# LayerNorm 1 in three column tiles, other halves for the wide matmuls, and the weight sums on one engine

**Profile.** One profiled execution on the slowest core, in us unless ns is written; L12 is line 12 of the kernel. 1 busy time (PEld: TensorE's weight loads), 2 busy tenths in 40 slices (PEclk: granted clock), 3 DMA queues, 4 the chain that ended last, 5 costly groups with the idle time before them and its releaser, 6 DMA issues.

```text
span 1612.7 us, 32250 instructions; the slowest of 8 cores (1604.5 to 1612.7 us)
## 1 busy us (share of the span) xinstructions
PE 1526.4 (95%) x12348; PEld 1153.5 (72%) x12348; DVE 936.8 (58%) x1291; ACT 512.8 (32%) x1029; POOL 326.7 (20%) x295
## 2 busy tenths in 40 slices
PE   4899999999979999899999999999999999999986
PEld 2466556887647688778677687786776877768876
DVE  0499999899646535662454544444444444441874
ACT  0011222432767612353023041150330411303566
POOL 2010000000021123402042140240421503200432
PEclk9999999999989999999999999999999999999988
DMA  9785774356399863525444746547447444682122
GB/s 131 117 143 101 149 150 118 96 119 116 65 156 166 160 140 88 130 53 105 79 79 79 131 80 105 105 83 127 79 82 128 80 82 77 136 153 53 47 90 78
DMA packets 78454, 171.72 MB, mean 106 GB/s; under 512 B 25264, under 2 KB 53328, under 8 KB 69088
## 3 DMA queue, kind: packets, MB, share of 16 engines
q0 software_dynamic: 38288, 114.53, 43.1%
q1 hardware_dynamic: 40016, 55.12, 13.3%
HBM read 260.78 MB, written 40.17 MB: 187 GB/s over the span
## 4 chain that ended last, share of the span: by engine, by line
PE 85%; DMA 6%; ACT 3%; issue 2%; DVE 2%; POOL 1%; DVEq 0%; ACTq 0%; POOLq 0%; SPq 0%
PE psum L1318 31%; PE psum L1397 24%; PE psum L675 23%; PE psum L1330 3%; DMA slots<-winP 3%; DMA vc<-cvP 3%; DVE acc L1597 1%; ACT cB L870 1%; DMA v<-vscr 1%; ACT acc L1547 1%; PE psum L1434 1%; PE psum L767 1%; PE psum L806 0%; POOL ln_Q L1228 0%; PE psum L773 0%
## 5 line engine op out<-in xcount | busy, mean ns | idle before, releaser
L1397 PE MATMUL psum<-hid,raw 128*128 128x344 bf16 x2688 | 393.3, 309 | 1.6 <-ACT hid L1517 1.6
L1397 PEld LDWEIGHTS psum<-hid,raw 128*128 128x128 bf16 x2688 | 262.9, 98 | 130.4 <-issue 1.9
L1005 DVE SCALAR_TENSOR_TENSOR cacc<-u_ext,pch_s,cacc 128x1062 f32<-128x1062 bf16 x210 | 264.4, 1314 | 1.0
L675 PE MATMUL psum<-xo_s,slots 128*128 128x344 bf16 (+2 forms) x1440 | 217.0, 313 | 5.5 <-DMA slots<-winP 5.5
L1683 DVE TENSOR_TENSOR acc<-psum,acc 128x344 f32<-128x344 f32 x240 | 123.9, 516 | 152.7 <-PE psum L1397 152.7
L675 PEld LDWEIGHTS psum<-xo_s,slots 128*128 128x128 bf16 x1440 | 141.4, 98 | 80.8 <-issue 6.2
L1506 ACT COPY tmp<-psum 128x516 f32<-128x516 f32 x72 | 42.0, 584 | 378.9 <-PE psum L1318 378.9
L1228 POOL TENSOR_TENSOR ln_Q<-ln_Q,tmp 128x516 f32<-128x516 f32 (+3 forms) x90 | 89.7, 996 | 183.7 <-ACT tmp L1541 99.3
L1266 POOL TENSOR_TENSOR raw<-raw 128x2048 bf16<-128x2048 bf16 x24 | 97.7, 4070 | 144.1 <-DVE X L1627 144.1
L525 POOL DMA_DIRECT2D slots<-winP x38 | 20.3, 546 | 386.6 <-PE psum L675 352.5
L1318 PE MATMUL psum<-oA,raw 128*128 128x258 bf16 x768 | 93.6, 273 | 3.3 <-ACT tmp L1497 3.2
(11 more groups left out here) (175 smaller groups left out, 2257.0 us busy)
## 6 DMA issues: line engine op xcount, KB each, us to landing
raw<-wupP POOLq DMA_DIRECT2D x32, 1024.0 KB, 8.3
raw<-wdnP POOLq DMA_DIRECT2D x28, 1024.0 KB, 8.2
slots<-winP POOLq DMA_DIRECT2D x38, 512.0 KB, 10.5
xr<-xTP SPq DMA_DIRECT2D x32, 258.0 KB, 3.6
wo<-woutP POOLq DMA_DIRECT2D x16, 512.0 KB, 21.8
ks<-ck SPq DMA_DIRECT2D x8, 1020.0 KB, 9.5
vs<-cv SPq DMA_DIRECT2D x8, 1020.0 KB, 13.4
xo_s<-xo POOLq DMA_DIRECT2D x8, 532.0 KB, 24.9
```

What stands on the lines that cost most here:

```text
L675: mm = pe.h.matmul(out, l, r, start=(i == 0), stop=(i == n - 1))
L1005: dve.h.scalar_tensor_tensor(out=o, in0=i_, scalar=pch[:, ch, j:j + 1], in1=o, op0=ALU.mult, op1=ALU.add).then_inc(*M.up("tap", ch, j))
L1397: mm = pe.h.matmul(ps(b, n), w[:, (1, 0, 3, 2)[2 * h2 + f2], j % 2, p, :], hid[(4 * blk + p) % 5][:, f2, t0:t0 + n], start=(k == 0), stop= ...
```

**Old kernel.**

| what | us |
|---|---|
| device time, median of 3 runs | 1618.88 |
| device time of the profiled execution | 1613.79 |
| span of its slowest core | 1612.7 |
| PE busy (95% of the span) | 1526.4 |
| DVE busy (58%) | 936.8 |
| ACT busy (32%) | 512.8 |
| POOL busy (20%) | 326.7 |
| attention and input projection, to the start of the output projection | 0 to 562 |
| output projection and LayerNorm 1 | 562 to about 693 |
| block 0 of the up-projection | about 693 to 750 |
| last block, after the last down-projection of block 6 | 1452.6 to 1612.7 |

**Computes.**

```python
def block_out(x, o_attn, c, w_out, ln1_g, ln1_b, w_up, w_down, ln2_g, ln2_b):
    mixed = jnp.concatenate([o_attn.astype(x.dtype).reshape(n, t, D_ATTN), c], axis=-1)
    z = jnp.einsum('nte,ed->ntd', mixed, w_out)
    h = layer_norm(DN_ALPHA * x + z, ln1_g, ln1_b)
    f = jnp.einsum('ntf,fd->ntd', jnp.square(jax.nn.relu(jnp.einsum('ntd,df->ntf', h, w_up))), w_down)
    return layer_norm(DN_ALPHA * h + f, ln2_g, ln2_b)
```

**Modification.** LayerNorm 1 and the output projection go by tiles of 516, 344 and 172 columns instead of two of 516; the second and third are projected in turns, the third four groups of features behind, and each of their products is one matmul into one bank. The residual rows (xr) are loaded by these tiles. Two steps of normalization follow each group instead of four. The last block goes by 392, 344, 184 and 112 columns. A wide product of 516 columns is split as 256 and 260, so that the result lies contiguously across two banks, and is read as one row of 516 columns; the rows of oA and cB are padded to 520 columns. GpSimd makes all three sums of the weights of a Strassen step, where VectorE made one (X52).

```diff
 HALF = 516
-TL = [(0, 516), (516, 264), (780, 144), (924, 108)]
+ROW = 520
+LT = [(0, 516), (516, 344), (860, 172)]
+TL = [(0, 392), (392, 344), (736, 184), (920, 112)]
...
+def xr_order():
+    order = [(0, dc) for dc in range(16)]
+    for st in range(20):
+        order += [(t, dc) for t, dc in ((1, st), (2, st - 4)) if 0 <= dc < 16]
+    return order
...
-    for t in range(2):
-        for dc in range(16):
-            steps.append(("out", t, dc))
-            xr_load()
-            if t == 1:
...
-                if dc == 0:
-                    steps.append(("stat", 0))
-                    todo += norm_order(0)
-                else:
-                    drain(4)
-    drain(99)
+    for dc in range(16):
+        steps.append(("out", 0, dc))
+        xr_load()
+    for st in range(20):
+        for t, dc in ((1, st), (2, st - 4)):
+            if 0 <= dc < 16:
+                steps.append(("out", t, dc))
+                xr_load()
...
+        if st == 0:
+            steps.append(("stat", 0))
+            todo += norm_order(0)
+        elif st == 17:
+            drain(99)
+            steps.append(("stat", 1))
+            todo += norm_order(1)
+        else:
+            drain(2)
     steps.append(("hsave", 0))
     for t in range(2):
         for i in range(8):
             p, fc = i // 2, i // 2 + 4 * (i % 2)
             steps.append(("up0", fc, t))
             if t == 0:
-                if i == 0:
-                    steps.append(("stat", 1))
-                    todo += norm_order(1)
-                drain(6)
+                if i == 1:
+                    drain(99)
+                    steps.append(("stat", 2))
+                    todo += norm_order(2)
+                drain(4)
...
-                for a in range(2):
-                    mm = pe.h.matmul(banks[bank + a][:, 0:HALF // 2], w, x[:, a * (HALF // 2):(a + 1) * (HALF // 2)],
-                                     start=(i == 0), stop=(i == n - 1))
+                pe.h.matmul(banks[bank][:, 256:512], w, x[:, 0:256], start=(i == 0), stop=(i == n - 1))
+                mm = pe.h.matmul(banks[bank + 1][:, 0:HALF - 256], w, x[:, 256:HALF], start=(i == 0), stop=(i == n - 1))
...
-                if x == 2:
...
+                if x == 0:
+                    ins = pool.h.tensor_tensor(out=X52[xs(s)], in0=r[:, 0:4:2, :], in1=r[:, 1:4:2, :], op=ALU.add)
+                elif x == 2:
+                    ins = pool.h.tensor_tensor(out=X1[xs(s)], in0=r[:, 1, :], in1=r[:, 2, :], op=ALU.add)
+                else:
+                    pool.wait_ge("ws", s, 0)
+                    ins = pool.h.tensor_tensor(out=r[:, 0:4:3, :], in0=r[:, 2:4, :], in1=r[:, 0:2, :], op=ALU.subtract)
+                ins.then_inc(*M.up("ws", s, x))
...
-            elif kind == "ws" and key[1] == 0:
...
-                dve.h.tensor_tensor(out=X52[xs(s)], in0=r[:, 0:4:2, :], in1=r[:, 1:4:2, :], op=ALU.add) \
-                    .then_inc(*M.up("wsV", s))
...
+                for f in range(2):
+                    x0, x1 = max(n0, f * HALF), min(n0 + n, (f + 1) * HALF)
+                    if x0 < x1:
+                        mm = narrow(banks[b][:, x0 - n0:x1 - n0],
+                                    [(w[:, (1, 0, 3, 2)[2 * f2 + c // 8], c % 8, :],
+                                      (oA if c < 8 else cB)[f][:, c % 8, x0 - f * HALF:x1 - f * HALF]) for c in range(16)])
```

More of the change, by code:

```diff
@@ L174, in xr_load @@
     def xr_load():
-        if xr_next[0] < 32:
+        if xr_next[0] < len(XRL):
             steps.append(("xr", xr_next[0]))
@@ L181, in drain @@
             steps.append(todo.pop(0))
-    for t in range(2):
-        for dc in range(16):
-            steps.append(("out", t, dc))
-            xr_load()
-            if t == 1:
[L188 to L191, removed]
-                if dc == 0:
-                    steps.append(("stat", 0))
-                    todo += norm_order(0)
-                else:
-                    drain(4)
-    drain(99)
+    for dc in range(16):
[6 more added lines that the diff above has]
+                xr_load()
+                if t == 2 and dc in (1, 3, 5, 13):
+                    steps.append(("wp", (1, 3, 5, 13).index(dc)))
+        if st == 0:
[7 more added lines that the diff above has]
+            drain(2)
     steps.append(("hsave", 0))
@@ L294, in back_banks @@
     for s in steps:
-        wide = s[0] in ("out", "up0") or (s[0] in ("up7", "dn7") and s[2] == 0)
-        if wide or s[0] == "stat" or s == ("statL", 0):
+        if s[0] == "up0" or s == ("stat", 0) or s[:2] == ("out", 0):
             bank[s] = (2 * (i % 3), 2)
             i += 1
-        elif s[0] in ("up7", "dn7"):
+        elif s[0] in ("out", "up7", "dn7"):
             bank[s] = (j % 6, 1)
@@ L404, in _build @@
     TMP = region(11392)
-    SM = region(8000)
+    SM = region(7744)
     assert cur[0] <= nc.sbuf_top, (cur[0], nc.sbuf_top)
@@ L430, in _build @@
     eps_c = small("eps_c", [128, 1], F32, 4)
-    assert so[0] <= SM + 8000, so[0] - SM
-    psum = nc.alloc_psum_tensor("psum", [128, 8, 512], F32).ap()
-    banks = [psum[:, i, :] for i in range(8)]
+    assert so[0] <= SM + 7744, so[0] - SM
+    psum = nc.alloc_psum_tensor("psum", [128, 8 * 512], F32).ap()
+    banks = [psum[:, i * 512:(i + 1) * 512] for i in range(8)]
     slots = at("slots", SL, [128, 6, 16, 128], BF16)
@@ L650, in xr_load @@
         if k >= 5:
-            sp.wait_ge("acc", "out", (k - 5) // 16, (k - 5) % 16)
-        sp.h.dma_start(out=xr[k % 5], in_=xTP_d[k // 16, k % 16]).then_inc(*M.up16("xr%d" % (k % 5), k))
+            sp.wait_ge("acc", "out", *XRL[k - 5])
+        t, dc = XRL[k]
+        t0, n = LT[t]
+        sp.h.dma_start(out=xr[k % 5][:, :n], in_=xTP_d[dc][:, t0:t0 + n]).then_inc(*M.up16("xr%d" % (k % 5), k))
     def sp_att(sp):
@@ L1183, in x_before, with two @@
         return U_STEPS[k - 2] if k >= 2 else None
[L1185 to L1190, removed]
+    def two(bank):
+        return psum[:, bank * 512 + 256:bank * 512 + 256 + HALF]
     def out_of(step):
         b, nb = BB[step]
-        if nb == 2:
-            return two(b), as_two
-        return ps(b, TL[step[2]][1]), lambda ap: ap
+        return two(b) if nb == 2 else ps(b, (LT if step[0] == "out" else TL)[step[1] if step[0] == "out" else step[2]][1])
     def temp_of(b, p, q):
@@ L1211, in stats_of @@
         if kind == "stat":
-            return ln1[t][0], ln1[t][1], tmp[3 + t], HALF
+            return ln1[t][0], ln1[t][1], tmp[3 + t % 2], LT[t][1]
         return ln2[t % 2][0], ln2[t % 2][1], tmp[4], TL[t][1]
     def stat_out(kind, t, i):
[L1217 to L1220, removed]
+        if (kind, t) == ("stat", 0):
+            return two(6 if i == 0 else BB[(kind, t)][0])
+        return ps(6 + i, stats_of(kind, t)[3])
     def pool_back(pool):
@@ L1243, in pool_back @@
                 if s < 4:
-                    pool.wait_ge("bk", "out", 1, (1, 3, 5, 13)[s])
+                    pool.wait_ge("bk", "out", 2, (1, 3, 5, 13)[s])
                 elif s < N_RING + 4:
@@ L1251, in pool_back @@
                 pool.h.dma_start(out=buf, in_=src.rearrange("p (q n) -> p q n", q=4)).then_inc(*M.up16(name, "w", s))
-            elif kind == "ws" and key[1] > 0:
+            elif kind == "ws":
                 s, x = key
@@ L1256, in pool_back @@
                 pool.wait_ge(name, "w", s)
-                if x == 2:
[L1258 to L1263, removed]
-                else:
-                    pool.wait_ge("wsV", s)
-                    pool.h.tensor_tensor(out=r[:, 0:4:3, :], in0=r[:, 2:4, :], in1=r[:, 0:2, :], op=ALU.subtract) \
-                        .then_inc(*M.up("wsP", s, 1))
+                if x_before(s) is None:
+                    pool.wait_ge("acc", "out", 2, 15)
+                else:
+                    pool.wait_ge(*w_done(x_before(s)))
+                if x == 0:
[6 more added lines that the diff above has]
+                ins.then_inc(*M.up("ws", s, x))
     def sp_back(sp):
@@ L1275, in sp_back @@
                 i, = key
-                sp.wait_ge("hT", i, 15)
+                sp.wait_ge("hT", 2 * i, 15)
+                sp.wait_ge("pad", 0)
                 sp.h.dma_start(out=hscr_d[i], in_=(cB[0] if i == 0 else oA[1]).rearrange("p c n -> p (c n)")) \
@@ L1316, in wide, with narrow @@
             for i, (w, x) in enumerate(terms):
-                for a in range(2):
-                    mm = pe.h.matmul(banks[bank + a][:, 0:HALF // 2], w, x[:, a * (HALF // 2):(a + 1) * (HALF // 2)],
-                                     start=(i == 0), stop=(i == n - 1))
+                pe.h.matmul(banks[bank][:, 256:512], w, x[:, 0:256], start=(i == 0), stop=(i == n - 1))
+                mm = pe.h.matmul(banks[bank + 1][:, 0:HALF - 256], w, x[:, 256:HALF], start=(i == 0), stop=(i == n - 1))
             mm.then_inc(*M.up("bk", *event))
[L1322 to L1328, removed]
+        def narrow(out, terms):
+            n = len(terms)
             for i, (w, x) in enumerate(terms):
```

(104 more changed lines are left out.)

54 lines of the change are left out of this document (26 added, 28 removed).

**Estimate beforehand.** From 562 us on TensorE was taken to bound the kernel, the chain of waits being nearly all its matmuls. Gains of 5.4 + 2 + 7 + 2, about 16 us off 1618.9, gave 1603 us, range 1589 to 1618.

**Outcome.** Run time went up by 2.6%.

The changed kernel takes 1662.0 us, against 1619.0 us of the kernel before: a ratio of 1.026 (95% interval 1.023 to 1.029). It is 2.6% slower. Both times are medians of four runs of which one was in a slower state (1765.5 and 1794.7 us); the ratio goes by the other three of each (1658.9 to 1664.5 against 1618.8 to 1619.1 us).

What follows compares the result with a forecast made beforehand.

Steps and rivals of the forecast that it cites:

- moving a sum to GpSimd at no cost: Strassen steps: GpSimd's work with the moved sums needs 10.7 us, under a step's 12.56 us, so counted as zero.
- The rival that was named: Strassen steps: VectorE's traffic stretches GpSimd's sums by a third, 14.3 us a step, costing 34 us, ending near 1637 us.
- The pairs of matmuls: Output projection, block 0, Strassen products: 1,856 pairs of 256 and 260 columns save about 2.9 ns each, about 5.4 us.
- LayerNorm 1 was to lose 7 us of TensorE's waits: LayerNorm 1: two normalization steps per output group and a 172-column last tile remove about 7 of 9.85 us idle.
- The last block was to gain 4 us: Last block: some 2 us from fewer down-projection matmuls and perhaps 2 us from smaller tiles.
- one matmul less per weight in the down-projection: Last block's down-projection: four matmuls per weight instead of five, some 2 us, an estimate.
- more even tiles: Last block: smaller tiles even it out, perhaps 2 us.

**Why the prediction was wrong.**

The prediction was 1603 us, 16 us faster, and the kernel became 43 us slower, 1662.0 against 1619.0 us.

**The step that failed: moving a sum to GpSimd at no cost.** The prediction compared GpSimd's work in a step, 10.7 us, with the step of 12.56 us, and counted zero because it fits. It does fit: the sums took 4.08, 2.12 and 4.05 us. But the load of an engine says nothing of what its work shuts out. VectorE's addition of two SBUF operands did not proceed beside GpSimd's sums. It was issued some 4.5 us into the step and ended about 0.55 us after the last sum, so that it took 6.5 us in place of 0.70. TensorE's next product then found no free PSUM bank: 17 waits, 42.8 us, and restarts of which some ran at a lower clock, so that TensorE's busy time in that stretch was 692.1 us instead of 676.4. Together that cost 58 us: the stretch of down-projections and Strassen steps took 741.5 us, and 683.1 us once the same sums on GpSimd waited for the two SBUF additions. That kernel, called below the one with the added waits, took 1602.6 us. With the sum back on VectorE alone it took 1603.8 us, and with GpSimd left as it was and one operand of the addition read from PSUM 1601.6 us; the kernel before with nothing but this sum moved took 1668.2 us. This is the main cause, shown from both sides. The 58 us less the 16 us that the rest of the change gained make, to within 1 us, the 43 us.

**The rival that was named had the direction wrong.** The prediction feared that VectorE would stretch GpSimd's sums by a third, and set 1637 us on it. The sums kept their lengths (4.08, 2.12 and 4.05 us), and VectorE was the one that was held. The rows to read were those of VectorE's operations that run while GpSimd does, sorted by where their operands lie: in the kernel before the evictions with one PSUM operand took 0.68 us beside GpSimd's large sum (831.86 to 835.93 us), but none of the trace's Strassen additions of two SBUF operands ran beside a sum. Elsewhere the trace of the kernel before did show the hold, in both directions. In LayerNorm 1 GpSimd's square additions (L1228) were stretched from about 1.3 to 3.2 us while VectorE normalized, and VectorE's addition to the sums (L1556, both operands in SBUF), issued beside a square addition, took 1.19 us instead of 0.70 and ended 0.56 us after it:

```profile
631.44 3.23 POOL L1228 TENSOR_TENSOR ln_Q<-ln_Q,tmp 128x516 f32<-128x516 f32 x1 [7.56 <-ACT tmp L1471]
...
642.88 1.27 POOL L1228 TENSOR_TENSOR ln_Q<-ln_Q,tmp 128x516 f32<-128x516 f32 x1 [7.68 <-ACT tmp L1471]
...
643.52 1.19 DVE L1556 TENSOR_TENSOR ln_S<-ln_S,acc 128x516 f32<-128x516 f32 x1 [0.17 <-DVE acc L1569]
```

The Trainium skill, on the page "SBUF — State Buffer", section "Who interferes with whom", states that a VectorE instruction with two SBUF inputs contends with a GpSimd instruction that reads SBUF, and that one with at most one SBUF input, outside certain two-port modes of VectorE, does not. The traces agree: 6.5 us for the addition with two SBUF operands, 0.69 us for the same addition with one operand from PSUM. The Trainium skill, in the section "Summary: rules for kernel authors" of that page, adds that of two that contend the second to issue is blocked until the first finishes. Here the measurement goes further: an addition issued at 857.92 us beside GpSimd's first sum, which ended at 858.70, ended only at 865.35, after two more sums that began later.

**The gains came, at other sizes, and their sum was met by luck.** It was forecast at 16 us; with the added waits on GpSimd the kernel was about 16 us faster than before (1602.6 against 1619.0). The parts were not as forecast:

- The pairs of matmuls were to give 2.9 ns each, all of it from the half of 256 columns (112.1 less 109.2), as if 260 columns cost what 258 do. From start to start the halves take about 109 and 111 ns, 220.0 ns a pair, and two of 258 columns 223.6 ns (the 112.1 held the end of the last matmul; without it they are 111.8 ns each). That is 3.6 ns a pair, for 1,856 pairs 6.6 us, not 5.4. The stretch of down-projections and Strassen steps shows it: its 1,288 pairs make 4.6 us, and with the added waits it took 683.1 us instead of 687.7.
- LayerNorm 1 was to lose 7 us of TensorE's waits and lost none: 10.1 us before, 10.2 us after. Smaller tiles moved the waits but did not remove them. The stage from the output projection to the first down-projection came out 2.6 us shorter on average over the eight cores (201.6 to 199.0). Its matmuls alone account for 3.0 us: it has 568 of the pairs, and the second half of the output projection has 256 more, whose new matmuls of 344 and 172 columns also take 220.0 ns together (824 times 3.6 ns).
- The last block was to gain 4 us and gained 8.4 us on the traced cores: TensorE's busy time in it fell from 134.9 to 129.0 us and its idle time from 25.2 to 22.7 us, while the mean granted clock rose from 0.93 to 0.97. Part of that is the core: averaged over all eight the gain was 7.7 us, since six of the eight cores were granted 0.95 or 0.96 before. The two parts of the forecast (one matmul less per weight in the down-projection, more even tiles) were not tried apart.

**What to carry to other kernels.**

That an engine has room in a step does not make it free: ask which operations of the neighbour will run at the same time, and whether they need what it holds. Work moved to GpSimd has a place in time as well as a length; here the same three sums cost 58 us when they ran in one row across a VectorE addition of two SBUF operands, and nothing when two of them waited for VectorE's two such additions. Where the overlap can't be avoided, reading one operand from PSUM took VectorE's addition out of the conflict; a bank was held a little longer, the step's other such addition was held 2.9 to 4.0 us instead, and TensorE waited for neither.

**What the runs showed of the hardware.**

- The hold lasted across instructions. VectorE's addition of two SBUF operands was issued at 826.75 us, before GpSimd's second sum had ended and before the third began at 828.64, and still came last, at 833.25: GpSimd's row of instructions without a gap kept it out, not one of them alone. The other way round it was not so: beside two normalization steps of VectorE in a row (631.24 to 636.84 us, 5.60 us instead of 4.51) GpSimd's square addition, issued at 631.44, ended at 634.67, before the second step did.
- A wait can cost more than itself. After 2.84 us without work TensorE's matmuls of 256 and 260 columns started 0.21 us apart, at the lower clock of 1.2 GHz (granted 0.69 on average over 4.9 us); after a wait of 1.85 us in the step before they started 0.11 us apart at once. In a stage of four steps with three waits TensorE's busy time was 52.9 us, against 49.5 us in the kernel with the added waits on GpSimd.
- Matmuls of 256 columns took 109 ns from start to start, of 260 columns 111 ns and of 264 columns 112.5 ns, but of 258 columns 111.8 ns, so the cost doesn't follow the number of columns alone. In the Strassen steps of the kernel before, the 258-column matmuls whose row starts at a multiple of 16 bytes in its tile took 109.2 ns, and the others (4, 8 or 12 bytes past one) 112.7 ns; the matmuls of 256 and 260 columns in the changed kernel, with its padded rows, all start at a multiple of 16 bytes. The row start alone is not it either: 264-column matmuls that start 8 bytes past a multiple of 16 took 112.7 ns, against 112.3 ns for those that start on one. Which condition makes the difference was not tried.
